# Key tails of a hybrid encoder moved from VectorE to GpSimd, and outer heads put ahead of the weight head

## The diff under test

GpSimd makes the tails of all eight key heads: the pairs 0, 1 and 2 each ahead of a weight tail, the last pair behind the mask of tile 7 (the eighth). VectorE makes none. The weight head `nb` + 3 and its tail move from the step ahead of the last key heads to step 9. In the channel groups ScalarE makes the outer heads ahead of the weight head.

```diff
-        LAST_KEYS_BEFORE = 6
+        LAST_KEYS_AFTER, LAST_HEAD_BEFORE = 7, 9
 # GpSimd
+            def keys_tail(m):
+                pool.wait_ge(w_tail, FIRST["nb"] + m - WHOLE)
+                pool.wait_ge(bias_ready, 1 + (EARLY if m < HEADS // 2 - 1 else LAST_KEYS_AFTER + 1))
+                for h in (2 * m, 2 * m + 1):
+                    pool.wait_ge(k_head, h + 1)
+                    G.tensor_tensor(kT[side_of(h, True), h], feat[side_of(h), m % 2], f32(kT[side_of(h), h]),
+                                    ALU.subtract).then_inc(k_tail, 1)
+                    pool.wait_ge(k_tail, h + 1)
...
             w_tails(FIRST["nb"] - 1)
-            for s in range(RING - 1):
-                w_tails(FIRST["nb"] + s)
+            for m in range(HEADS // 2 - 1):
+                keys_tail(m)
+                w_tails(FIRST["nb"] + m)
             for n in range(EARLY, HEADS * HALVES):
                 mask_bias(n)
-                if n == 2 * EARLY - 1:
+                if n == LAST_KEYS_AFTER:
+                    keys_tail(HEADS // 2 - 1)
+                if n == LAST_HEAD_BEFORE:
                     w_tails(FIRST["nb"] + RING - 1)
 # VectorE
-            def keys_tail(m):
-                for h in (2 * m, 2 * m + 1):
-                    dve.wait_ge(k_head, h + 1)
-                    V.tensor_tensor(kT[side_of(h, True), h], feat[side_of(h), m % 2], f32(kT[side_of(h), h]),
-                                    ALU.subtract).then_inc(k_tail, 1)
             keys(0)
-            keys_tail(0)
             keys(1)
             maximum(0)
             maximum(1)
-            keys_tail(1)
...
             keys(2)
-            keys_tail(2)
             keys(3)
...
             for i in range(EARLY + 1, STEPS + 1):
-                if i == LAST_KEYS_BEFORE:
-                    keys_tail(HEADS // 2 - 1)
                 if i - 1 < TILES:
                     maximum(i - 1)
 # ScalarE, channel groups
-                head(FIRST["u"] + g + RING)
                 if g < FNET_GROUPS - 1:
                     for k in WINDOW_AFTER[g]:
                         window_head(k)
+                head(FIRST["u"] + g + RING)
 # ScalarE, attention
             for i in range(EARLY, STEPS + 1):
-                if i == LAST_KEYS_BEFORE - 1:
+                if i == EARLY + 1:
+                    keys_head(HEADS // 2 - 1)
+                if i == LAST_HEAD_BEFORE:
                     head(FIRST["nb"] + RING - 1)
-                    keys_head(HEADS // 2 - 1)
```

## The computation

```python
h = rms_norm(x, norm1_g)
u_f, q, k, v, g = split(h @ w_in)                  # 512 wide each, g 2048
g = sigmoid(g + b_gate)
a_branch = fft2(u_f).real @ w_fa                   # over positions and channels of 4 groups
n_branch = neighbourhood_attention(q, k, v, rpb) @ w_nb   # 8 heads, window 8 x 16, softmax(q k + bias) v
x = x + (g[0] * a_branch + g[1] * n_branch) @ w_out
up = dwconv3(rms_norm(x, norm2_g) @ w_up)          # 5632 wide
x = x + (silu(up_gate) * up_val) @ w_down
return rms_norm(x, final_g)
```

## The kernel as it stood

| | before |
|---|---|
| median of 3 runs | 507.68 us |
| the profiled execution's own time | 508.29 us |
| span of its slowest core (core 2) | 506.5 us |
| spans of the 8 cores | 486.8 to 506.5 us |
| TensorE busy | 480.4 us (95%) |
| VectorE busy | 284.4 us (56%) |
| ScalarE busy | 284.8 us (56%) |
| GpSimd busy | 279.7 us (55%) |
| TensorE's share of the chain that ended last | 79% |

### One profiled run, no edit

How to read it: one execution, slowest core, us unless ns; L and a number is a source line. 1 busy time by engine, 2 the same in 40 slices (tenths; PEclk the granted TensorE clock), 3 DMA queues, 4 the chain that set the end, 5 groups by cost and what they waited for, 6 DMA issues and landing times.

```text
span 506.5 us, 8936 instructions; the slowest of 8 cores (486.8 to 506.5 us)
## 1 busy us (share of the span) xinstructions
PE 480.4 (95%) x3502; PEld 462.5 (91%) x3502; DVE 284.4 (56%) x615; ACT 284.8 (56%) x487; POOL 279.7 (55%) x136
## 2 busy tenths in 40 slices
PE   2999999999899999999799999999999999999993
PEld 1879999999899899998689999999999999999992
DVE  0678664962777859364873746765555656400034
ACT  3755677444555524284583666766666666543343
POOL 0007525940356317116430788798888888898820
PEclk9998888888888889999799999999999999999997
DMA  7999993108533511120261655566656565566602
GB/s 192 281 315 276 277 314 106 65 1 224 191 109 111 201 64 43 41 73 17 73 202 49 207 165 181 161 201 190 192 182 192 174 189 185 173 193 205 186 0 84
DMA packets 24377, 79.59 MB, mean 157 GB/s; under 512 B 2928, under 2 KB 6416, under 8 KB 24080
## 3 DMA queue, kind: packets, MB, share of 16 engines
q1 hardware_dynamic: 24336, 79.02, 50.9%
HBM read 77.96 MB, written 1.05 MB: 156 GB/s over the span
## 4 chain that ended last, share of the span: by engine, by line
PE 79%; DMA 10%; DVE 5%; ACT 3%; issue 2%; POOL 1%; SPq 0%; DVEq 0%; ACTq 0%
PE psum L1400 52%; PE psum L1725 11%; DMA w_raw<-in_weights 8%; PE psum L1448 7%; PE psum L1628 3%; DMA gates<-in_x_own 2%; ACT w L1077 1%; PE psum L1618 1%; PE psum L1545 1%; POOL w L545 1%; PE psum L1418 1%; PE psum L1592 1%; DVE kT L857 1%; DVE psum L974 1%; DVE ho L764 0%
## 5 line engine op out<-in xcount | busy, mean ns | idle before, releaser
L545 POOL TENSOR_TENSOR w<-w_raw,w 128x1024 fp32r<-128x1024 f32 x106 | 253.6, 2402 | 186.1 <-ACT w L1077 186.0
L1077 ACT ACTIVATE w<-w_raw 128x1024 fp32r<-128x1024 f32 x107 | 113.4, 1060 | 109.4 <-PE psum L1400 69.1
L1400 PE MATMUL psum<-h,w 128*128 128x258 f32 x1056 | 127.0, 282 | 0.0
L1400 PEld LDWEIGHTS psum<-h,w 128*128 128x128 f32 x1056 | 126.6, 189 | 0.1
L1400 PE MATMUL psum<-hc,w 128*128 128x258 f32 (+1 forms) x696 | 92.5, 296 | 0.7 <-POOL w L545 0.3
L1400 PEld LDWEIGHTS psum<-hc,w 128*128 128x128 f32 x696 | 90.7, 206 | 2.0 <-issue 1.1
L1725 PE MATMUL psum<-hid,w 128*128 128x256 f32 x528 | 60.3, 276 | 0.4 <-DVE w L597 0.4
L1725 PEld LDWEIGHTS psum<-hid,w 128*128 128x128 f32 x528 | 60.0, 188 | 0.6 <-DVE w L597 0.6
L1400 PE MATMUL psum<-ho,w 128*128 128x480 f32 x192 | 45.5, 395 | 0.0
L1004 DVE TENSOR_TENSOR upf<-psum,rstd 128x258 f32<-128x258 f32 x44 | 18.7, 426 | 45.7 <-PE psum L1400 45.6
L1400 PEld LDWEIGHTS psum<-ho,w 128*128 128x128 f32 x192 | 37.8, 199 | 5.5 <-issue 0.5
(11 more groups left out here) (185 smaller groups left out, 587.9 us busy)
## 6 DMA issues: line engine op xcount, KB each, us to landing
w_raw<-in_weights SPq DMA_DIRECT2D x111, 512.0 KB, 4.8
st<-in_x_all SPq DMA_DIRECT2D x16, 512.0 KB, 14.2
bias<-in_bias SPq DMA_DIRECT2D x16, 220.0 KB, 3.0
comb<-in_x_outer SPq DMA_DIRECT2D x2, 960.0 KB, 8.9
w_early<-in_weights SPq DMA_DIRECT2D x3, 512.0 KB, 18.3
tab<-in_tab SPq DMA_DIRECT2D x1, 1040.0 KB, 12.3
gates<-in_x_own SPq DMA_DIRECT2D x4, 258.0 KB, 9.1
x<-in_x_own SPq DMA_DIRECT2D x1, 1032.0 KB, 5.3
```

Of the source, the lines that this page charges most:

```text
L545: G.tensor_tensor(place(s, 1), source(s), f32(place(s, 0)), ALU.subtract).then_inc(w_tail, 1)
L1077: nc.scalar.activation(place(s, 0), source(s), ACT.Copy).then_inc(w_head, 1)
L1400: last = mm(dst, left(x, k), right(z, k), start=start and n == 0 and (x, z) == SPLIT[0], stop=stop and n == len(ks) - 1 and (x, z) == SPLI ...
```

## On the chip

The kernel now needs 1.4% less time.

The change took the kernel from 507.35 us (median of 4 runs, 506.77 to 507.89) to 499.65 us (median of 4, 499.25 to 501.15): a ratio of 0.986, 95% interval 0.9839 to 0.9882, or 7.7 us less. The prediction said 503.0 us with a range of 500.5 to 506.8.

What follows compares the result with a forecast made beforehand. TensorE was taken to bound both stages, so only its gaps and clock could give time back: 507.7 - 3.5 (3.0 gap, 1.5 clock, less 1.0 late masks) - 1.2 (channel groups) = 503.0 us, range 500.5 to 506.8.

Steps and rivals of the forecast that it cites:

- the two places: Attention, where TensorE waits 3.0 us for VectorE's maximum, and channel groups, where it waits 2.4 us for group data's low parts.
- 3.0 for the gap: Attention: TensorE's 3.0 us wait before the score of tile 7, for VectorE's maximum behind two key tails, should nearly close.
- 1.5 for the clock on average over the cores: Attention, behind the gap: clock averaging 0.53 for 6 us stretches work by up to 3 us; 1.5 us counted as gain.
- Less 1.0 for late masks: Attention: masks 8 and 9 and the weight tail follow the key tails; mask 10 may come 1 to 2 us late.
- The change takes eight tails off VectorE: Attention: moving key tails to GpSimd, at about 1.7 to 1.9 us each, should nearly close the 3.0 us gap.
- 1.2 of the 2.4 us: Channel groups: window tails start 1 us earlier, outside GpSimd's tail, saving VectorE over 1 us per group; 1.2 us counted.
- The way to the other side: Attention: GpSimd's longer queue delays masks, its key tails collide with VectorE, remaining maxima wait; about 509 us; slower 0.08.

Runs made afterwards that it cites:

- the whole change again: The changed kernel, unaltered, measured once more beside the kernel before on a chip with cores at either clock: 498.93 us against 506.46.

## Looking back

### Why the prediction was right in its direction and too small in its size

The kernel took 499.65 us where 507.35 were measured beside it, 7.7 us less. The forecast was 4.7 us less (503.0), and 499.65 lies 0.85 us below the range's lower end. The direction, the two places and the first gap were right. The step that failed most is the term for the channel groups: 1.2 us counted, with the wrong cause, and 3.0 measured on the slowest core. The second is the 1.0 us taken off for late masks, which did not come late. The third is what the attention's pause cost beyond its 3.0 us of waiting and its slow clock, 0.9 us, which was not counted. And most of the attention's gain has another cause than the one given.

**The main cause of the outcome.** TensorE lost two sets of pauses and, in the attention, the half-clock stretch behind one. In the attention the stretch from the first to the last transpose of probabilities takes 26.3 us instead of 31.4 on average (5.1 less); in the channel groups the stretch from the first projection to the first product behind the groups takes the slowest core 32.1 us instead of 35.1 (3.0 less). Run alone on a chip near full clock, the attention part took 490.74 us and the groups part 489.50 where the kernel before took 496.13: 5.4 and 6.6 us. On another chip the whole change was worth 12.0 us by the longest span of cores near full clock.

**"3.0 for the gap": right.** The wait of 3.0 us is gone on every core; VectorE's maximum now ends 1.7 us before TensorE needs it. From the start of the product with the values to the start of the score that waited, every core took 4.9 us before and takes 1.54 after, so the gap was worth 3.4 us, a little more than the wait says.

**"1.5 for the clock on average over the cores": about right, but 0.5 us beside it was left out.** From the waiting score to the first halo score the cores took 5.83 us on average before and take 4.00 after. What that stretch costs behind a pause at a clock of 1.00 is shown by two cores: with a pause of 2.46 us put back into the changed kernel and nothing else touched, one core of eight stayed at 1.00 and took 4.49 us; with the outer heads first in the first group alone, which leaves the wait of 3.0 us, one core stayed at 1.00 and took 4.49 as well. So 0.5 us is lag behind the pause, and the clock's part before was about 1.3 us on average and 2.2 on core 2 (6.66 us), whose granted clock was 0.53 for 6 us. Averaging over the cores was not what failed: the slowest core gained 5.1 us in the attention, and so did the cores on average. That the pause brings the slow clock is shown: with the pause put back, the clock fell to about half behind it on seven cores of eight, for example to 0.53 for 3 us, and the transposes took 4.3 us more on average. It does not do so every time, as the eighth core shows. The Trainium skill, "TensorE: Matmul & The Clock Gate", section "What's actually happening", says that the default state is throttled and activity releases it; the trace agrees on the cores that slowed, with 1.00 ahead of the pause, 0.53 behind it and 1.00 after more work.

**"Less 1.0 for late masks": did not happen.** Masks 8 and 9, which GpSimd adds to the tiles' biases, ran at 240.88 behind the key tails, the weight tail at 243.41, masks 10 to 13 from 245.75, and TensorE waited for none.

**"The change takes eight tails off VectorE" as what closes the gap: mostly not the cause.** With all key tails left on VectorE and only the weight unit's head and tail moved later, the transposes took 27.7 us: 3.7 of the 5.1 us. The two last key tails then took 1.87 us instead of 4.23, because no GpSimd operation ran beside them, and they began 0.6 us sooner after the maximum ahead of them (1.26 instead of 1.88 us from its start), because ScalarE no longer made the weight head before the key heads. Putting the last pair on GpSimd as well gave 1.4 us more, the first three pairs nothing. The prediction named the collision, but took it for a detail of the gap, and it read one of the two tails as stretched where both were: 2.48 us beside the weight tail and 1.72 beside the mask behind it. The Trainium skill, "SBUF — State Buffer", section "SBUF: two separate sides", says that VectorE with two SBUF inputs and a GpSimd operation that reads SBUF lock each other out for a whole instruction; the trace agrees: a key tail alone took 0.92 us and one beside the weight tail 2.48, while the maximum, with one input in PSUM, took 0.60 beside GpSimd's key tail.

**"1.2 of the 2.4 us" in the channel groups: too small, with a wrong cause.** The prediction saw the window tail of 2.37 us beside GpSimd's weight tail. The larger of the two waits (1.55 us) had another root: ScalarE stood 4.49 us at a weight head whose unit had not landed, and the outer heads, VectorE's window tails and the next rotation stood behind it. With the outer heads first in the first group alone, and the collision of the second group left in place (2.38 us), the groups took 32.1 to 32.3 us at the slower clock and 29.0 and 29.7 near full clock, against 32.1 and 29.0 with the whole change. On the slowest core the stretch gave 3.0 us, the 2.4 of the waits and 0.6 that the waits do not show. A row naming the DMA that ended ScalarE's idle time would have shown it before; it was in the timeline that the collision was read from.

**The way to the other side**, GpSimd's longer queue delaying each maximum to about 509 us, did not show. GpSimd had room: 59% busy after, and none of TensorE's listed waits names it on any core.

**The sum.** On the slowest cores of the two profiles the groups gave 3.0 us where 1.2 were counted and the attention 5.1 where 3.5 were; 0.2 us came from an earlier start. Against that, 1.1 us were lost between the groups and the attention, where the clock rose from 0.81 later (0.81 in 190 to 195 us against 0.94 before). No run shows that this loss belongs to the change: in another execution of the whole change the cores at 0.81 took 87.2 to 87.3 us there, less than the 88.4 to 88.9 of the kernel before. Without it the fall would have been larger and the forecast further off. What makes the clock rise when it does stays open.

### What to carry to other kernels

An engine works its list in order, so a step that waits for a load must not stand ahead of steps whose data are there: putting the outer heads ahead of the weight head in the channel groups was worth 6.6 us alone on a chip near full clock. Before an operation is moved to another engine, look at what runs beside it: most of the attention's gain (3.7 of 5.1 us) came from moving one weight head and its GpSimd tail away from two VectorE operations, not from moving those. Price a pause of TensorE with what stands behind it: here a wait of 2.46 us cost 3.3 us on the core whose clock stayed full, and 4.4 on average on the seven whose clock fell.

### What the runs showed of the hardware that was not expected

- In one execution some cores ran at a granted clock of 0.81 from about 40 us to between 180 and 200 us and others at 1.00, and which ones changed from run to run: cores 2 to 5 in the profile of before, all eight after, cores 0, 1, 4 and 5 in the whole change again (496.1 to 497.1 us there, 477.2 to 480.9 on the others). The cores near 0.93 are thus not those of one die. The Trainium skill, "TensorE: Matmul & The Clock Gate", section "Seeing it yourself", tells of a peak-current limiter that takes a whole die to 13/16 (81.2%); the level agrees with 0.81, the grouping by die does not, and the measurement decides.
- The same pause costs differently by core: behind the 3.0 us pause of before, the clock of core 2 averaged 0.53 in 245 to 251 us and that of core 4 0.72, and the transposes took 32.2 and 31.3 us. Of the 32 cores of the four profiles that have this pause (3.0 or 2.46 us), 30 fell to the slow clock behind it and two did not; of the 40 cores of the five profiles without it, none fell in the attention.
- A late load costs more at a faster clock. In the kernel before ScalarE waited 4.2 us for the unit on core 1, near full clock, and on core 4, at 0.81; the groups took 33.7 and 34.9 us there, 4.7 and 2.8 more than the 29.0 and 32.1 without the wait.
- With the key tails gone from VectorE another operation met GpSimd: a division of 128x440 took 2.30 us at 218.36 where 0.45 is usual, beside a weight tail. TensorE shows no wait for it.
